# Attention on ScalarE: the exponentials of the next tile ahead of the copies of the turned weights

## What was changed

In every tile of both attentions the exponentials of tile t+1 move in the list from behind the turns, copies and products of tile t to a place ahead of them. `Exponentials` has instructions on ScalarE only, so the order of every other engine stays as it was.

```diff
             out += fill(t, 1)
+            if t < last:
+                out += part(Exponentials, t + 1)
             for n in range(len(self.groups(*divmod(t, ST))) + 1):
                 out += part(Values, t, n)
                 if n == 0:
                     out += fill(t, 2)
-            if t < last:
-                out += part(Exponentials, t + 1)
             out += fill(t, 3)
```

## What the kernel has to compute

```python
# first block (causal, 8 heads)
scores = einsum('bqhd,bkhd->bhqk', q_i, k) * scale
scores = scores + c_i[:, :, :, None] - c[:, :, None, :]
probs  = softmax(where(causal, scores, -inf))
out    = einsum('bhqk,bkhd->bqhd', probs, v)
# last layer (6 heads, two softmaxes each)
s = einsum('bqhcd,bkhcd->bhcqk', q_blk, k)
p = softmax(where(allowed, s + bias[None, :, None], -inf))
attn = p[:, :, 0] - lam * p[:, :, 1]
out  = einsum('bhqk,bkhe->bqhe', attn, v)
```

## Baseline

| what | value |
|---|---|
| time, median of 3 runs | 3363.44 us (3352.05 to 3365.93) |
| the profiled execution: time, span | 3360.08 us, 3358.8 us |
| TensorE matmul busy | 2869.6 us, 85% |
| VectorE busy | 1713.3 us, 51% |
| ScalarE busy | 988.9 us, 29% |
| mean granted TensorE clock | 0.934 |
| 301.5 to 345 us (first attention, 43.5 us): TensorE, VectorE, ScalarE busy | 38.18, 25.55, 20.97 us |
| 3040 to 3084 us (second attention, 44 us): TensorE, VectorE, ScalarE busy | 40.29, 31.58, 23.38 us |

### One profiled run, no edit

How to read it: one execution, slowest core, us unless ns; L and a number is a source line. 1 busy time by engine, 2 the same in 40 slices (tenths; PEclk the granted TensorE clock), 3 DMA queues, 4 the chain that set the end, 5 groups by cost and what they waited for, 6 DMA issues and landing times. The chain is left out here.

```text
span 3358.8 us, 49940 instructions
## 1 busy us (share of the span) xinstructions
PE 2869.6 (85%) x20746; PEld 2299.7 (68%) x20746; DVE 1713.3 (51%) x3034; ACT 988.9 (29%) x1803; POOL 688.4 (20%) x531
## 2 busy tenths in 40 slices
PE   7978878799999999689999867777758899998767
PEld 6766666588888888467788546666637678766545
DVE  3425555544444444675554167676644433467534
ACT  3214444311111111633221211121134222244543
POOL 2112233211101110252111022222112211122123
PEclk9988999899999999899999979899979899999978
DMA  3111032011111111122112100000022201010222
GB/s 105 45 50 39 14 101 69 25 57 44 51 50 44 44 57 45 38 79 84 38 39 66 46 1 3 3 3 3 23 93 82 94 20 51 27 38 29 83 77 76
DMA packets 196449, 162.45 MB, mean 48 GB/s; under 512 B 5200, under 2 KB 173818, under 8 KB 195458
## 3 DMA queue, kind: packets, MB, share of 16 engines
q1 hardware_dynamic: 196226, 159.26, 15.1%
HBM read 137.19 MB, written 22.05 MB: 47 GB/s over the span
## 5 line engine op out<-in xcount | busy, mean ns | idle before, releaser
L721 PE MATMUL ps<-r,r 128*128 128x512 f32 (+1 forms) x2304 | 944.0, 410 | 142.4 <-DVE r L686 115.4
L722 PE MATMUL ps<-r,r 128*128 128x512 f32 (+1 forms) x2304 | 914.5, 397 | 0.0
L723 PE MATMUL ps<-r,r 128*128 128x512 f32 (+1 forms) x2304 | 912.8, 396 | 0.0
L721 PEld LDWEIGHTS ps<-r,r 128*128 128x128 f32 x2304 | 446.4, 194 | 274.2 <-DVE r L686 128.9
L667 POOL TENSOR_TENSOR sb<-sb 128x1024 f32<-128x1024 f32 x138 | 280.6, 2039 | 1350.3 <-DMA sb<-in_w_ffn_up 488.6
L723 PEld LDWEIGHTS ps<-r,r 128*128 128x128 f32 x2304 | 445.4, 193 | 95.3
L722 PEld LDWEIGHTS ps<-r,r 128*128 128x128 f32 x2304 | 446.3, 194 | 92.3 <-issue 6.2
L2234 PE MATMUL ps<-sb 64*64 64x64 f32 (+2 forms) x8832 | 298.2, 225 | 122.3 <-DVE sb L2485 29.5
L2234 PEld LDWEIGHTS ps<-sb 64*64 64x64 f32 (+1 forms) x8832 | 277.3, 135 | 151.3 <-issue 99.3
L686 DVE TENSOR_TENSOR r<-sb,r 128x1024 fp32r<-128x1024 f32 x198 | 274.2, 1392 | 192.1 <-ACT r L681 191.7
L681 ACT CAST r<-sb 128x1024 fp32r<-128x1024 f32 x198 | 204.9, 1044 | 228.3 <-POOL sb L667 228.2
(11 more groups left out here) (276 smaller groups left out, 3604.8 us busy)
## 6 DMA issues: line engine op xcount, KB each, us to landing
sb<-in_w_out SPq DMA_DIRECT2D x36, 512.0 KB, 4.1
sb<-in_a_w_in SPq DMA_DIRECT2D x29, 512.0 KB, 4.0
sb<-in_w_ffn_gate SPq DMA_DIRECT2D x22, 512.0 KB, 3.9
sb<-in_w_ffn_up SPq DMA_DIRECT2D x22, 512.0 KB, 3.9
sb<-in_w_ffn_down SPq DMA_DIRECT2D x22, 512.0 KB, 3.4
sb<-in_w_in SPq DMA_DIRECT2D x17, 512.0 KB, 4.0
sb<-in_x SPq DMA_DIRECT2D x16, 512.0 KB, 5.5
xs<-sb SPq DMA_DIRECT2D x4, 2048.0 KB, 9.5
```

What stands on the lines that cost most here:

```text
L721: pe.matmul(self.out, w.hi[:, q, self.cols], hi, start=(q == 0), stop=False)
L722: pe.matmul(self.out, w.hi[:, q, self.cols], lo, start=False, stop=False)
L723: ins = pe.matmul(self.out, w.lo[:, q, self.cols], hi, start=False, stop=(q == w.nk - 1))
```

## A guess before measuring

The prediction took TensorE to bound the first attention's tiles, with short waits and nothing to fill a hole. From 3363 us it added 48 for the first attention and took off 15 for the second: 3396 us, range 3358 to 3425.

## On the chip

The kernel now needs 4.3% more time.

| | before | after |
|---|---|---|
| time, median of 4 runs | 3358.88 us | 3505.07 us (3492.76 to 3515.19) |
| ratio to before | | 1.0431, 95% interval 1.0398 to 1.0463 |
| the profiled execution: span | 3358.8 us | 3491.3 us |
| mean granted TensorE clock | 0.934 | 0.915 |
| first attention, first scores to last output copy | 252.65 to 440.53: 187.9 us | 252.45 to 551.64: 299.2 us |

The kernel became 4.3% slower. The first attention lost 111.3 us and the second 21.1 us; together they are 132.4 of the 132.5 us between the two spans. The profiled execution after is the fastest of its four (3492.76 us), so the medians lie further apart, by 146 us.

What follows compares the result with a forecast made beforehand.

Steps and rivals of the forecast that it cites:

- A tile of the first attention loses about 1.7 us: First attention: each tile loses about one exponential (0.77 us) plus the first group's product (0.8); 32 tiles 54 us, net plus 48.
- The forecast chain: First attention, full-size tile: maximum at 334.54, exponential 1.03 us, copy 0.58, then first product near 336.4 instead of 333.41.
- the 6 us taken off for an earlier turn of the output: First attention: earlier exponentials release the output's turn a little sooner, taking 6 us off the 54 us loss.
- 45 us of 54 us of waiting for the scaled output: Second attention: TensorE waits 32.2 + 21.7 us for the scaled output behind the exponentials; early exponentials remove some 45 us.
- Late copies cost the second attention 30 us: Second attention: uncovered late copies in tiles of 768 keys and more lose 3.5 us per head, 8 in the last two.
- the forecast minus 15: Second attention, net: some 45 us less waiting for the scaled output against 30 us lost to late copies.
- The way to not slower: Both attentions: fill covers second's copies, all 54 us go, first loses 27: about 3336 us; chances faster 0.08, within 0.5% 0.16.

## Review

### Why the prediction was wrong in size and right in direction

The main cause of the loss (146 us between the medians, 132.5 between the profiled executions): in both attentions the ScalarE copy that releases a tile's first product by the values now stands behind two exponentials which themselves wait for VectorE's maxima of the next tile; and in the first attention, where no other work fills it, this wait also brings TensorE's clock down to half in the larger tiles. With the tile's first copy alone put ahead of the exponentials again the kernel took 3371.88 us, against 3362.77 before. Of the 132.5 us, 21 are the second attention. The first attention's 111 split into wait and clock as 53.6 and 57.6 us by TensorE's idle and busy time, and as 48.1 and 63.2 us by the kernel in which matmuls added into the wait kept the clock up.

- *A tile of the first attention loses about 1.7 us, in sum 48 us after a small gain.* The mechanism held, and the close sum is in part luck. The forecast chain (maximum, 1.03 us of exponential, copy, product) is in the trace as told: with matmuls added to keep the clock up, the first product of a tile of 768 keys came 6.06 us after the tile's first scores, and 3.24 before, so 2.8 us later, where the forecast had 3.0. With the clock kept up, the second and third pair of heads lost 13.3 us each, or 1.66 us a tile. The first attention as a whole took 236.0 us instead of 187.9: 48.1 us more. But the 6 us taken off for an earlier turn of the output were not there to gain: TensorE waited for the scaled output for 1.8 us in the whole first attention before, and for 1.6 after. That the sum met 48 all the same comes from the first pair, which lost only 8.5 us, as the added matmuls also raised its clock, from 0.78 to 0.91.
- *Nothing was charged for the clock.* This is the step that failed most: the sum left every TensorE duration as it was before. The waits turned a first attention at a granted clock of 0.94 into one at 0.71, the same 1088 matmul instructions took 219.5 us instead of 161.9, and a tile of 768 keys took 14.10 us, where the wait alone, with the clock kept up, made it 9.77 us. The Trainium skill, page "TensorE: Matmul & The Clock Gate", section "HAM oscillation — how this bites in real kernels", describes a loop in which each pass waits, the array's clock drops, and each pass begins at half rate. The trace agrees for the large tiles: in the tile of 768 keys the clock was 0.50 from the first product on, for 8.62 us of work without a gap.
- *In the second attention 45 us of 54 us of waiting for the scaled output (which VectorE divides by its sums and TensorE then turns) go.* The wait did go, but it was mis-sized: 54 us was the sum of the wait of the weight loads (32.2 us) and of the matmuls (21.7 us), and these are largely the same waits seen twice. In the kernel before, one such pair stands in the timeline so:

```profile
3077.26 0.14 PEld L1859 LDWEIGHTS ps<-sb 128*128 128x128 f32 x1 [1.90 <-DVE sb L1851]
3077.27 0.33 PE L1859 MATMUL ps<-sb 128*128 128x128 f32 x1 [1.07 <-DVE sb L1851]
```

Both end with the same VectorE instruction, at the same moment; only the matmuls' row says for how long TensorE multiplied nothing. Over the whole second attention that row held 25.7 us, and 0.9 us after.
- *Late copies cost the second attention 30 us.* It was 44.1 us by the wait of the products for their copies (3.3 to 47.4 us). The filled-in work was forecast to cover all but the tiles of 768 keys and more, and those of the last two heads; it covered tiles of up to 256 keys. By the starts of the score matmuls, tiles of 384 and 512 keys lost 0.3 to 0.5 us each in the first four heads and 0.7 to 1.0 in the fifth, tiles of 640 keys 1.1 to 1.2 us. Tiles of 768 and 896 keys lost 1.2 and 1.4 to 2.6 us in the first four heads, and 3.2 and 4.1 in the fifth, which has little to fill with. Gain and loss together made plus 21.1 us of the forecast minus 15.
- *The way to not slower: filling covers every late copy and the first attention loses half.* Neither happened: the second attention had 47.4 us of uncovered waits and the first lost 111 us.

Of the 109 us between 3505 measured and 3396 forecast, the first attention is 63 us (111.3 less the forecast 48; the clock is 58 to 63 of it) and the second 36 us (21.1, and 15 the other way); the remaining 10 us lie within the spread of the runs (3492.76 to 3515.19).

### What to carry to other kernels

An instruction that is moved ahead on an in-order engine brings its own waits along: before the move, ask what releases it, and what stands behind it that the bottleneck engine is waiting for; here the order "first copy, then exponentials" kept TensorE supplied. Where the bottleneck is TensorE, a new wait in a loop can cost twice, as idle time and as slower work behind it: here 53.6 us of idle time came with 57.6 us of slower work. Tiles that lost 0.8 to 1.2 us by the wait paid next to nothing for the clock, those that lost 2.5 us and more paid another 3.7 to 4.3, and matmuls that filled the wait saved that. And waits of weight loads and of matmuls in front of the same instruction are one wait; take the matmuls' row.

### What the runs showed of the hardware that was not expected

The clock fell behind waits of less than 2 us each. TensorE's timeline of the kernel after, early in the fourth pair:

```profile
480.13 0.33 PE L1859 MATMUL ps<-sb 128*128 128x128 f32 x1
480.30 0.38 PE L1810 MATMUL ps<-sb 128*128 128x128 f32 x2
482.34 0.63 PE L1819 MATMUL ps<-sb 128*128 128x64 f32 x4 [1.66 <-ACT sb L1830]
482.90 0.92 PE L1740 MATMUL ps<-sb 64*128 64x384 f32 x4
483.74 0.33 PE L1859 MATMUL ps<-sb 128*128 128x128 f32 x1
483.91 0.60 PE L1810 MATMUL ps<-sb 128*128 128x128 f32 x4
486.49 1.08 PE L1819 MATMUL ps<-sb 128*128 128x64 f32 x8 [1.98 <-ACT sb L1830]
487.50 1.69 PE L1740 MATMUL ps<-sb 64*128 64x512 f32 x4
```

The granted clock around it, in the same kernel:

```profile
482.00:487.50 5.50, 3.18 (x22) 2.33 (x22) 2.66 (x12) 2.13 (x8) 1.44 (x2) 1.00 0.01 1
488.00:490.00 2.00, 2.00 (x8) 0.89 (x5) 0.89 (x4) 0.27 (x1) 0.02 (x1) 0.50 0.00 0
```

The clock had stood at 1.00 from 472 us on; the last long wait, of 3.73 us, had ended at 465.75. After it came waits of 0.21 and 0.82 us, and then two, of 1.66 and 1.98 us, with work between them, before the fall; the clock was still at 1.00 when the second wait ended, and at half more than a microsecond later, so that the work behind the wait paid for it. The Trainium skill, page "TensorE: Matmul & The Clock Gate", section "A second HAM failure mode: psum-queue depth-cycling", tells of clocks that swing where TensorE idles briefly and often between groups of matmuls; the trace agrees, with these two waits. The same scores of 512 keys, four instructions, took 1.13 us in the kernel before at a clock of 1.00 and 1.69 us here.
